# Two transformer blocks with a dense expert layer: the places of VectorE's and ScalarE's splits behind the experts, one low part, and three bank rings

## The diff under test

In the stages out, pg and wo VectorE takes the result of block n out and then makes the low part of slot n+3 (`walk_late`), where it did so in the other order, or one block later. The low part of the second slot of qk2 comes to VectorE from GpSimd, behind the sums of squares. In the first step of qk2 ScalarE copies the raw q and k ahead of the root and of the two splits, and VectorE takes the reciprocal ahead of its splits. In up, ScalarE makes one split ahead of each convolution's first tap and one behind it, and VectorE's splits are taken one pair of slots further on. The banks of nat, rs2 and wo go round in another order.

```diff
--- before.py
+++ after.py
@@ -80,7 +80,7 @@
     if n < EXPERT:
         return n in (1, 3, 5, 7, 9, 11, SLOT0["wout"] + 1, SLOT0["wout"] + 3, SLOT0["wq"] + 1, SLOT0["wq"] + 3)
     if AFTER <= n < SLOT0["wo2"] + 2 * NE:
-        return n in (AFTER + 5, SLOT0["w_in2"] + 2 * NE + 1, SLOT0["w_in2"] + 2 * NE + 3)
+        return n in (AFTER + 5, *(SLOT0["w_in2"] + 2 * NE + i for i in (1, 2, 3)))
     return n % 2 == 1 and n >= AFTER
 
 
@@ -422,8 +422,8 @@
                  "va": (2, 6, 0, 1), "vd": (2, 0, 1, 6, 2, 6), "gn": (0, 1, 2, 6),
                  "out": (3, 4, 5), "scr": (2, 3), "fb": (2, 3, 0, 1),
                  "u": (5, 6, 4), "g": (2, 3, 0, 1), "lin4": (5, 6, 0, 1), "qk": (4, 5, 0, 1),
-                 "nat": (4, 0, 5, 1), "turn": (7,), "head": (6,), "scr3": (2, 3, 6), "mean": (2, 3), "mean2": (6, 4),
-                 "rs2": (6, 4, 0, 7), "wo": (5, 1, 4, 0), "end": (6,),
+                 "nat": (4, 5, 0, 1), "turn": (7,), "head": (6,), "scr3": (2, 3, 6), "mean": (2, 3), "mean2": (6, 4),
+                 "rs2": (6, 4, 5, 7), "wo": (0, 1, 4, 5), "end": (6,),
                  "ple": (2, 3, 5, 6), "pg": (0, 1, 4)}
         order = load_order()
         src = {"D": A["dense"], "U": A["eu"], "V": A["ev"]}
@@ -461,6 +461,14 @@
                     continue
                 evac(n)
                 yield
+
+        def walk_late(cur, split, evac):
+
+            for n in range(8):
+                evac(n)
+                split(cur[0] + n + NSPL)
+            cur[0] += 8
+            cur[1] += 64
 
         def nothing(*_):
             pass
@@ -1241,12 +1249,12 @@
             segs = ((0, 128), (128, 384))
             for what, i in second_steps():
                 if what == "pair":
-                    step()
-                    step()
-                    std(3, ("bank7", "o"))
-                    warm(ACT.Exp, 61)
                     raw2(0)
                     raw2(1)
+                    std(3, ("bank7", "o"))
+                    step()
+                    step()
+                    warm(ACT.Exp, 61)
                 elif what == "lin":
                     step()
                     raw2(i)
@@ -1310,7 +1318,7 @@
                     c = f + 22 * j
                     t = e.activation(uv[:, j, :], pv[:, j, :], ACT.Identity, scale=col("cw2", c), bias=col("cb", c))
                 t.then_inc(*up("act_conv", ("conv0", f)))
-                if f == 0:
+                if f < 21:
                     step()
                 w.wait_ge(*at("conv", f, 0))
                 e.activation(uv[:, 0, :], uv[:, 0, :], ACT.Silu).then_inc(*up("act_conv", ("silu", f)))
@@ -1323,10 +1331,10 @@
             step()
             step()
             std(4, ("bank7", 5))
-            step()
-            up_evac(1)
-            up_evac(3)
-            run(walk(cur, 40, 8, split, lambda n: up_evac(n + 4), True))
+            for f in range(22):
+                if f < 21:
+                    step()
+                up_evac(2 * f + 1)
             run(walk(cur, 8, 22, split, square_x(5)))
             w.wait_ge(*at("sums", 5, 7))
             e.activation(rsF[:, 0:2], bank(7)[:, 0:2], ACT.Sqrt, bias=SM[:, 63:64]).then_inc(*up("act_norm", ("std", 5)))
@@ -1591,7 +1599,7 @@
                 e.tensor_tensor(XT[:, n, :], XT[:, n, :], psum("dn", n)[:, 0:256],
                                 ALU.add).then_inc(*up("dve_x", ("xt", 5, n), ("ev", "dn", n)))
 
-            run(walk(cur, 8, 8, split, residual("out", 1), pair=True))
+            walk_late(cur, split, residual("out", 1))
 
 
             def q_first(n):
@@ -1864,26 +1872,20 @@
                     sum_up(3, n - 3)
 
             rstd(2)
-            for n in range(9):
-                pg_add(n)
-                if n == 1:
-                    split(cur[0] + NSPL)
-                    split(cur[0] + NSPL + 1)
-                elif 1 < n < 8:
-                    split(cur[0] + n + NSPL)
-            cur[0] += 8
-            cur[1] += 64
+            walk_late(cur, lambda n: split(n) if n < SLOT0["w_in2"] + 2 * NE + 2 else None, pg_add)
+            pg_add(8)
             gained(3, 7)
             sum_up(3, 6)
             sum_up(3, 7)
+            split(SLOT0["w_in2"] + 2 * NE + 2)
 
 
             segs = ((0, 128), (128, 384))
             for what, i in second_steps():
                 if what == "pair":
-                    step()
-                    step()
                     rstd(3)
+                    step()
+                    step()
                     for t_ in range(2):
                         w.wait_ge(*at("sin", t_))
                         dst = (sinr, cosr)[t_]
@@ -1964,7 +1966,7 @@
                 e.scalar_tensor_tensor(mixT[:, 1, g, :], psum("pl", g)[:, 0:256], col("psc", g),
                                        mixT[:, 0, g, :].bitcast(f32), ALU.mult, ALU.subtract).then_inc(
                     *up("dve_part", ("mix", g), ("ev", "pl", g)))
-            run(walk(cur, 8, 8, split, residual("wo", 4), pair=True))
+            walk_late(cur, split, residual("wo", 4))
 
             def act_low(f):
                 w.wait_ge(*at("acthi", f))
@@ -1983,11 +1985,9 @@
                                     ALU.mult).then_inc(*up("dve_conv", ("scaled", f)))
                 if f:
                     act_low(f - 1)
-                else:
-                    split(cur[0] + 2 + NSPL)
-                for i in range(2):
-                    if f > 1 or f == i == 1:
-                        split(cur[0] + NSPL)
+                for _ in range(2):
+                    if f < 21:
+                        split(cur[0] + 2 + NSPL)
                     cur[0] += 1
                     cur[1] += 8
                 w.wait_ge(*at("conv0", f))
```

More of the change, by code:

```diff
@@ L1243, in act_program @@
                 if what == "pair":
+                    raw2(0)
+                    raw2(1)
+                    std(3, ("bank7", "o"))
                     step()
                     step()
-                    std(3, ("bank7", "o"))
                     warm(ACT.Exp, 61)
-                    raw2(0)
-                    raw2(1)
                 elif what == "lin":
@@ L1883, in dve_program @@
                 if what == "pair":
+                    rstd(3)
                     step()
                     step()
-                    rstd(3)
                     for t_ in range(2):
```

## What the kernel has to compute

```python
# block 1
h = rms_norm(x, norm_mix); proj = h @ w_in            # q, k, v of two attentions, two gates
x = x + (sigmoid(gate_na) * (out_na @ w_branch_na)
         + sigmoid(gate_dil) * (out_dil @ w_branch_dil)) @ w_out
h = rms_norm(x, norm_ffn)
x = x + peer_ffn(h, ...)                              # 16384 experts, 8 heads, top 16 of each
h = rms_norm(x, norm_ple)
x = x + sigmoid(h @ w_ple_gate) * (p @ w_ple)
# block 2
h = rmsnorm(x, norm_mix_g); p, q, k, v = split(h @ w_in_2)
q, k = apply_rope(q), apply_rope(k)                   # rows of 64, cos and sin of the positions
attn = softmax(q1 k1) - lam * softmax(q2 k2)          # differential attention, 4 heads
x = x + concat([pool(p), rmsnorm(attn @ v)]) @ w_o
h = rmsnorm(x, norm_ffn_g)
gate, val = split(causal_dwconv(h @ w_up, conv_w, conv_b))   # 3 taps
x = x + (silu(gate) * val) @ w_down
return rmsnorm(x, norm_final_g)
```

## Baseline

| | before |
|---|---|
| time, median of 3 runs | 1428.05 us (1427.66 to 1428.82) |
| the profiled execution: its own time, its span | 1429.47 us, 1426.9 us |
| TensorE matmul busy | 1392.8 us, 98% |
| TensorE weight load busy | 1361.6 us, 95% |
| VectorE busy | 991.8 us, 70% |
| ScalarE busy | 692.8 us, 49% |
| GpSimd busy | 397.8 us, 28% |
| chain that ended last, TensorE's share | 89% |
| the same, VectorE's and ScalarE's shares | 5% and 4% |
| mean granted TensorE clock | 0.992 |

### Profiler output for the unedited kernel

One profiled execution on the slowest core, in us unless ns is written; L12 is line 12 of the kernel. 1 busy time (PEld: TensorE's weight loads), 2 busy tenths in 40 slices (PEclk: granted clock), 3 DMA queues, 4 the chain that ended last, 5 costly groups with the idle time before them and its releaser, 6 DMA issues.

```text
span 1426.9 us, 28045 instructions
## 1 busy us (share of the span) xinstructions
PE 1392.8 (98%) x11486; PEld 1361.6 (95%) x11486; DVE 991.8 (70%) x2241; ACT 692.8 (49%) x1188; POOL 397.8 (28%) x186
## 2 busy tenths in 40 slices
PE   6999999999999999999999999999999899899998
PEld 6888899999999999999999999999999889899998
DVE  3573435759998888999976666776667753777643
ACT  5554546545454444444443333333345655666653
POOL 3635456578800000000000000000000543584442
PEclk9999999999999999999999999999999999999999
DMA  7424235555665444444456766665665434455563
GB/s 276 143 75 133 88 108 178 176 165 178 189 193 180 148 149 148 149 148 149 148 176 190 230 190 191 188 186 189 191 187 170 148 119 121 150 172 178 183 199 107
DMA packets 65095, 234.99 MB, mean 165 GB/s; under 512 B 7228, under 2 KB 7612, under 8 KB 64968
## 3 DMA queue, kind: packets, MB, share of 16 engines
q1 hardware_dynamic: 64968, 233.20, 51.6%
HBM read 232.13 MB, written 1.05 MB: 163 GB/s over the span
## 4 chain that ended last, share of the span: by engine, by line
PE 89%; DVE 5%; ACT 4%; issue 1%; DMA 0%; POOL 0%; SPq 0%; DVEq 0%; ACTq 0%
PE PS L534 89%; ACT SPL L965 2%; DVE SPL L1344 1%; PE PS L656 1%; DMA RAW<-in_dense 0%; DVE ub L1999 0%; DVE HF L1361 0%; DVE ub L1996 0%; DVE ub L2003 0%; ACT ub L1311 0%; DVE HXb L1373 0%; DVE PS L1387 0%; DVE HS L1366 0%; POOL SPL L2026 0%; ACT HS L990 0%
## 5 line engine op out<-in xcount | busy, mean ns | idle before, releaser
L965 ACT ACTIVATE SPL<-RAW 128x1024 fp32r<-128x1024 f32 x432 | 454.4, 1058 | 561.1 <-PE PS L534 558.4
L2026 POOL TENSOR_TENSOR SPL<-RAW,SPL 128x1024 fp32r<-128x1024 f32 x150 | 367.3, 2451 | 1012.3 <-ACT SPL L965 1011.9
L534 PE MATMUL PS<-HS,SPL 128*128 128x256 f32 x4656 | 571.4, 282 | 15.7 <-DVE SPL L1344 15.7
L534 PEld LDWEIGHTS PS<-HS,SPL 128*128 128x128 f32 x4656 | 554.3, 189 | 18.5 <-issue 16.9
L1344 DVE TENSOR_TENSOR SPL<-RAW,SPL 128x1024 fp32r<-128x1024 f32 x282 | 350.0, 1243 | 233.6 <-ACT SPL L965 232.2
L534 PE MATMUL PS<-asp,SPL 128*128 128x256 f32 x3072 | 358.7, 279 | 0.0
L534 PEld LDWEIGHTS PS<-asp,SPL 128*128 128x128 f32 x3072 | 358.5, 188 | 0.1
L534 PE MATMUL PS<-HXb,SPL 128*128 128x256 f32 x720 | 91.9, 288 | 5.5 <-DVE SPL L1344 4.6
L534 PEld LDWEIGHTS PS<-HXb,SPL 128*128 128x128 f32 x720 | 88.5, 191 | 7.7 <-DVE SPL L1344 4.8
L1719 DVE TENSOR_SCALAR oh<-CC,T3f 128x128 f32<-128x128 f32 x256 | 87.7, 343 | 0.0
L1718 DVE TENSOR_SCALAR oh<-CC,T3f 128x128 f32<-128x128 f32 x256 | 72.0, 281 | 0.0
(11 more groups left out here) (253 smaller groups left out, 1175.1 us busy)
## 6 DMA issues: line engine op xcount, KB each, us to landing
RAW<-in_dense SPq DMA_DIRECT2D x176, 512.0 KB, 3.6
RAW<-in_eu SPq DMA_DIRECT2D x128, 512.0 KB, 3.6
RAW<-in_ev SPq DMA_DIRECT2D x128, 512.0 KB, 4.3
bias<-in_nab SPq DMA_DIRECT2D x2, 768.0 KB, 8.4
XT<-in_xT SPq DMA_DIRECT2D x4, 256.0 KB, 6.5
out_y<-HF SPq DMA_DIRECT2D x4, 256.0 KB, 2.4
c<-in_c SPq DMA_DIRECT2D x1, 960.0 KB, 7.2
c<-in_c SPq DMA_DIRECT2D x1, 512.0 KB, 5.3
```

The source lines that it names most:

```text
L534: return e.matmul(out, l, r, start=start, stop=stop, skip_group_check=skip)
L965: e.activation(spl(n)[0], raw(n), ACT.Copy).then_inc(*up("act_high", ("hi", n)))
L2026: e.tensor_tensor(lo, raw(n), hi.bitcast(f32), ALU.subtract).then_inc(*up("pool_low", ("lo", n)))
```

## On the chip

Change in run time: -0.32%.

| | before | changed |
|---|---|---|
| time, median of 7 runs each | 1428.82 us (1427.66 to 1429.50) | 1424.14 us (1421.91 to 1425.58) |
| ratio, with its 95% interval | | 0.9968 (0.9957 to 0.9980) |
| the profiled execution: its own time, its span | 1429.47, 1426.9 us | 1425.47, 1423.1 us |
| TensorE matmul busy | 1392.8 us | 1394.4 us |
| VectorE busy | 991.8 us | 1010.2 us |

The changed kernel is 0.32% faster, 4.7 us by the medians and 3.8 us by the two profiled spans. The forecast was 12 us. VectorE is busy for 18.4 us more, though the change gives it one low part more (about 1.2 us) and nothing else: some of its instructions must take longer. By the sums of the two traces the 22 products `ub<-ub` of up went from 11.7 to 26.8 us, and the scalings of the sine and the cosine from 1.1 to 5.2.

The account below looks back on a forecast made before the run. TensorE, busy 98% of the span, was taken to bound the kernel. Removed waits of 9.2 us and 2.8 us of clock loss behind them summed to 12 us, giving 1416 us, in a range of 1410 to 1423.

Parts of the forecast that it names:

- the terms of the stages pg, nat and wo: Waits removed: 2.5 us in pg by an earlier low part, 1.2 in nat by new banks, 1.3 in wo.
- those of up and of qk2: Waits removed: in up 2.5 us by an earlier split and 0.8 from four short waits; in qk2 0.9.
- 2.5 ahead of the eighth block: In up, moving the split that held TensorE for 2.52 us ahead of a convolution wins 2.5 us.
- 0.8 for four short ones: In up, four of the eight short waits of TensorE go, giving 0.8 us.
- the 1.7 us that the clock cost behind them: 192 matmuls take 25.06 us where 23.3 would be even; part of this clock loss was counted as won.
- its way to the other side: In up, VectorE and ScalarE fall behind, holding TensorE some 0.3 us per step, 6.6 in all; about 1430 us; slower: 0.04.
- the work of either other engine fits in: In up, TensorE needs about 5.8 us for a pair of blocks, enough for ScalarE's or VectorE's work, so no slowdown.
- The second step that failed: qk2: In qk2, copying the raw q and k ahead of the root removes 0.9 us of TensorE's waiting.
- the clock's 1.3: After pg's 3.38 us wait, 120 matmuls take 15.90 us, undisturbed 14.59; the clock loses 1.3 us, partly won back.
- Nat's new banks: Nat's first two banks hold qk2's fourth and fifth results, not fourth and sixth; of a 1.85 us wait, 1.2 is won.
- the clock's 1.7: At nat, 24 matmuls take 4.63 us behind the 1.85 us wait; the clock loses 1.7 us, partly won back.
- the fear that the softmax stood close behind: At nat, VectorE's softmax work follows closely, so only 1.2 us of the 1.85 us wait was counted as won.

## Review

### Why the prediction was wrong

It forecast 1416 us in a range of 1410 to 1423, and 1424.14 us were measured, 4.7 us faster than before where 12 had been forecast. The direction held and so did the terms of the stages pg, nat and wo; those of up and of qk2 did not. (Of the stages, pg is the gate behind the experts, qk2 and nat are the second block's projection, up and dn its last two matrix products.)

**The step that failed: up.** The prediction counted 3.3 us of waits won there, 2.5 ahead of the eighth block and 0.8 for four short ones, and a part of the 1.7 us that the clock cost behind them. The runs show 5.3 us lost. With the splits of up put back and all else as changed the kernel took 1418.80 us and not 1424.14; with only these splits moved, the kernel before went up to 1433.91 us. The wait ahead of the eighth block did go, the four short ones did not (1.25 us in all, 0.87 before), and the first 22 of up's 44 blocks took 4.1 us less than before; the last 22 took 3.4 us more and dn 6.1. The prediction had named this as its way to the other side, with about 0.3 us for each of the 22 steps, and then put it aside because "the work of either other engine fits in". The busy sums do fit in: VectorE was busy 81% of the last 22 blocks (1283 to 1343 us). What doesn't is the round. Each step takes a pair of blocks, a gate and its value, through four taps of the convolution on VectorE and then the gated product `ub<-ub`. ScalarE's split of a slot stands behind its last work on the pair before, VectorE's low part behind that split, its four taps behind the low part, the product behind them, and ScalarE's next high part behind the product. From the chain of waits of the changed kernel, 1330 to 1345 us (start, length, work):

```profile
1335.29 1.05 ACT SPL L973
...
1336.37 1.23 DVE SPL L1352
1337.59 0.40 DVE ub L1996
...
1338.93 0.49 DVE ub L1999
...
1339.52 1.45 DVE ub L2003
...
1340.99 0.02 ACT actT L1326
...
1341.31 1.05 ACT SPL L973
```

TensorE does not appear in it. One round takes 6.02 us (1335.29 to 1341.31), and TensorE, which needs 61.87 / 11 = 5.62 us for two blocks in dn where nothing holds it, took 66.51 / 11 = 6.05 in the last 22 blocks of up, against 63.11 / 11 = 5.74 in the kernel before. That is the 0.3 us a step that had been put aside, in 11 of the 22 steps. The granted clock was 1.00 there in both. TensorE's matmuls are busy for 98% of these blocks, and no wait of theirs is listed; the loss was read from the length of the stage. The weight loads show where TensorE stands, once in each round:

```profile
1340.79 5.74 PEld L542 LDWEIGHTS PS<-HS,SPL 128*128 128x128 f32 x48 [0.28 <-issue]
```

This load begins 0.12 us after GpSimd's low part of the round has ended (1340.67), and so it is in the other rounds. GpSimd waits for ScalarE's high part in each of them, and so goes with the round. The results of up fell behind as well, and TensorE reached the last of them in dn 3.00 us too early.

**Why the round is that long: VectorE was held by GpSimd.** The product of two tiles in SBUF takes 0.43 us alone and took 1.44 in the last 22 blocks of the changed kernel. GpSimd's low part beside it, from the timelines of GpSimd and VectorE:

```profile
1338.26 2.41 POOL L2026 TENSOR_TENSOR SPL<-RAW,SPL 128x1024 fp32r<-128x1024 f32 x1 [3.61 <-ACT SPL L973]
```

```profile
1339.52 1.44 DVE L2003 TENSOR_TENSOR ub<-ub 128x256 f32<-128x256 f32 x1
```

GpSimd ends at 1340.67 and the product at 1340.96: it began while GpSimd was at work and ended 0.29 us after it. In the kernel before the product came only when GpSimd had finished, at 1310.15, and took 0.43 us:

```profile
1307.65 2.50 POOL L2026 TENSOR_TENSOR SPL<-RAW,SPL 128x1024 fp32r<-128x1024 f32 x1 [3.24 <-ACT SPL L965]
```

```profile
1310.53 0.43 DVE L2003 TENSOR_TENSOR ub<-ub 128x256 f32<-128x256 f32 x1
```

The taps, which read one of their tensors from PSUM, took 0.47 to 0.48 us beside GpSimd as without it. With GpSimd's low parts in up cut to 8 columns, and the order left as changed, the product took 0.42 us, the round 5.60 us, and the kernel 1415.00 us. With the old order and GpSimd's low parts whole, the product took 0.43 us and the kernel 1418.80. So it takes both, the order and GpSimd's work: the new order moved the product into GpSimd's time and made it part of the closed round. Without the 1.0 us the round would be 5.0 us long by an estimate from its own pieces (6.02 less 1.44, plus 0.42), less than the 5.62 that TensorE needs. The cut also makes GpSimd's own low part 2.2 us shorter; that this alone would not have shortened the round is argued from the chain above, in which neither GpSimd nor TensorE appears. The Trainium skill states the rule, SBUF — State Buffer, section "Who interferes with whom": a VectorE instruction with two SBUF inputs contends with a GpSimd instruction that reads SBUF, and the one that starts first holds the other off entirely. The trace agrees, with the 1.44 us against 0.43 and the end 0.29 us after GpSimd's.

**The second step that failed: qk2.** The prediction took 0.9 us off for copying the raw q and k ahead of the root. That wait went, but TensorE then stood 2.67 us for a rotated product and ran its next 24 matmuls in 4.71 us where 3.2 are even. From the first matmul of qk2 to the first scores the stretch grew from 19.0 to 21.3 us. So 2.3 us were lost where 0.9 had been counted as won. The cause is the same meeting: the scalings of the sine and the cosine, 0.65 and 0.41 us before, now ran beside two of GpSimd's low parts, as VectorE's and GpSimd's timelines show:

```profile
1130.45 2.60 DVE L1892 TENSOR_TENSOR sinr<-sinr,RS 128x256 f32<-128x256 f32 x1
1132.97 2.59 DVE L1892 TENSOR_TENSOR cosr<-cosr,RS 128x256 f32<-128x256 f32 x1
```

```profile
1129.46 5.82 POOL L2026 TENSOR_TENSOR SPL<-RAW,SPL 128x1024 fp32r<-128x1024 f32 x2 [10.70 <-ACT SPL L973]
```

With those two low parts cut to 8 columns the scalings took 0.42 and 0.41 us, the wait was gone, and the kernel took 1420.60 us, 3.5 us less.

**What held.** In pg, putting the fourth slot's low part ahead of the take-out was to save 2.5 us and the clock's 1.3: ple and pg became 4.7 us shorter, and with this order alone undone the kernel took 1429.28 us, 5.1 us more. The forecast of this step was a little small, and the prediction did not see one reason: it took the low part's 2.30 us as its cost, but some 1.1 of them (2.30 less 1.23) went by beside a low part of GpSimd, which had begun first. In the changed kernel VectorE begins first and needs 1.23. VectorE and GpSimd, in the kernel before and then in the changed one:

```profile
1107.58 2.37 DVE L1344 TENSOR_TENSOR SPL<-RAW,SPL 128x1024 fp32r<-128x1024 f32 x1
```

```profile
1106.52 2.35 POOL L2026 TENSOR_TENSOR SPL<-RAW,SPL 128x1024 fp32r<-128x1024 f32 x1 [6.24 <-ACT SPL L965]
```

```profile
1104.40 1.23 DVE L1352 TENSOR_TENSOR SPL<-RAW,SPL 128x1024 fp32r<-128x1024 f32 x1 [0.25 <-ACT SPL L973]
```

```profile
1105.40 2.49 POOL L2026 TENSOR_TENSOR SPL<-RAW,SPL 128x1024 fp32r<-128x1024 f32 x1 [6.23 <-ACT SPL L973]
```

Nat's new banks were to save 1.2 us and the clock's 1.7 (the rows give 1.5: the 24 matmuls took 4.63 us behind the wait, and blocks of 24 beside them 3.1). With the rings undone the kernel took 1427.79 us, 3.7 more; the fear that the softmax stood close behind was not borne out. In wo 1.3 us were forecast and 2.0 seen between the traces; out gave 1.6 that the prediction did not count. Ahead of up the change thus won 9.1 us, new wait of qk2 included, and up and dn gave back 5.4.

The main cause of the measured outcome, then: the order in pg (5.1 us) and the banks of nat (3.7 us) made the kernel faster, and the splits of up, where VectorE's product now met GpSimd's low part in a closed round, cost 5.3 us of it. These numbers are not a strict sum: they come from different runs, each known against the kernel before to about 1.5 to 3 us either way, and their differences to about 2 to 3.5.

### What to carry to other kernels

Where two engines in fixed order feed each other, add up the round (every instruction from one engine's to the other's and back) and compare it with the bound engine's period; busy shares say nothing of it, and a split that is moved to the front to serve TensorE becomes part of the round that it joins. Before an instruction with two SBUF operands is moved on VectorE, look at what GpSimd does at its new time, and at its old one: 0.43 us became 1.44 round after round, and 0.65 became 2.60 once, enough to undo the gain of the move. When an engine is 98% busy and every instruction looks right, compare the length of the stage with its count of matmuls.

### What the runs showed of the hardware that was not expected

VectorE's hold is not a slowing in proportion: the product ended 0.29 us after the GpSimd instruction in which it began, and the cosine 0.28 us after its own (1135.56 against 1135.28), though one had waited 1.0 us and the other 2.2. It works the other way as well. In the kernel with the cut low parts of qk2, GpSimd's subtraction of 8 columns took 1.14 us beside VectorE's low part of 1127.87 to 1129.09, and 0.20 us two microseconds later, alone:

```profile
1128.02 1.14 POOL L2027 TENSOR_TENSOR SPL<-RAW,SPL 128x8 fp32r<-128x8 f32 x1 [10.70 <-ACT SPL L973]
1130.48 0.20 POOL L2027 TENSOR_TENSOR SPL<-RAW,SPL 128x8 fp32r<-128x8 f32 x1 [1.32 <-ACT SPL L973]
```

The wait of 3 us in dn cost nearly twice its length. Behind it the granted clock stood at 0.50, the lower of the two levels (1.2 GHz), for some 6 us (stretches of the changed kernel: length, TensorE busy, matmuls, granted clock, share and rate of the DMA):

```profile
1357.00:1359.00 2.00, 1.22 (x5) 0.50 0.00 0
1359.00:1361.00 2.00, 2.00 (x12) 0.50 0.23 49
1361.00:1363.00 2.00, 2.00 (x11) 0.50 0.73 229
1363.00:1365.00 2.00, 2.00 (x17) 0.85 0.74 248
1365.00:1369.00 4.00, 4.00 (x36) 1.00 0.39 134
```

The 465 matmuls behind it took 57.14 us, where 465 x 62.03 / 528 = 54.6 would be even: 2.5 us more. In three other kernels with the same wait they took 56.31 to 57.21 us. What a wait costs in clock was not the same each time. Behind 1.85 us of waiting at nat the granted clock fell to 0.50 in the kernel before, and stayed at 1.00 in the kernel with the old rings. Behind the wait ahead of the eighth block of up it fell to 0.50 in the kernel before (2.52 us), and stayed at 1.00 with up's old splits in the changed kernel (2.45 us). Behind the same wait of 2.7 us in qk2 the next 24 matmuls took from 4.17 to 5.66 us in five executions.
